# Order of exponentials and transposed copies on ScalarE in the attention stage of a two-layer block

### What does this kernel compute?

```python
def one_block(args):
    q_blk, c_blk, b = args
    q_pos = N_META + b * BLOCK + jnp.arange(BLOCK)
    sb = jnp.einsum('bqhd,bkhd->bhqk', q_blk, k) * scale
    sb = sb + c_blk[..., None] - cum[:, :, None, :]
    sb = jnp.where(k_pos[None, :] <= q_pos[:, None], sb, NEG_INF)
    pb = jax.nn.softmax(sb, axis=-1)
    return jnp.einsum('bhqk,bkhd->bqhd', pb, v)
```

### What does the change do?

In each step of ScalarE's loop the exponentials of item n now stand ahead of the copies of the transposed probabilities of item n-2. No instruction is added or removed, and the waits inside the two functions are as they were.

```diff
             for n in range(len(ITEMS) + 3):
+                if n < len(ITEMS):
+                    exps(n)
                 if 2 <= n < len(ITEMS) + 2:
                     take_turned(n - 2)
-                if n < len(ITEMS):
-                    exps(n)
                 if n >= 3:
                     take_mixed(n - 3)
```

### What does the profiler show before the change?

One profiled execution on the slowest core, in us unless ns is written; L12 is line 12 of the kernel. 1 busy time (PEld: TensorE's weight loads), 2 busy tenths in 40 slices (PEclk: granted clock), 3 DMA queues, 4 the chain that ended last, 5 costly groups with the idle time before them and its releaser, 6 DMA issues.

```text
span 3434.3 us, 37298 instructions
## 1 busy us (share of the span) xinstructions
PE 2880.8 (84%) x13340; PEld 2018.4 (59%) x13340; DVE 1811.9 (53%) x3718; ACT 956.0 (28%) x1587; POOL 1062.0 (31%) x722
## 2 busy tenths in 40 slices
PE   5999889999898998999889897777877787778776
PEld 4967779999566886778867673333333333333222
DVE  1046143310656553146932335777777777777765
ACT  2245333322556225233453321111111111111100
POOL 2310224443000001344413343444434344444332
PEclk9989989999899999999999998999999999999999
DMA  3200112223211001221122238999999999999998
GB/s 112 75 24 1 50 55 87 90 91 95 92 62 44 1 1 56 88 89 56 33 91 86 80 99 326 395 394 391 410 404 400 401 405 404 394 395 409 400 400 340
DMA packets 115454, 671.84 MB, mean 196 GB/s; under 512 B 16376, under 2 KB 17656, under 8 KB 49152
## 3 DMA queue, kind: packets, MB, share of 16 engines
q0 software_dynamic: 73728, 536.90, 38.2%
q1 hardware_dynamic: 31536, 114.83, 10.7%
q10 hardware_dynamic: 10064, 18.43, 1.6%
HBM read 663.79 MB, written 6.32 MB: 195 GB/s over the span
## 4 chain that ended last, share of the span: by engine, by line
PE 44%; issue 24%; DMA 14%; DVE 13%; ACT 3%; POOL 2%; DVEq 0%; ACTq 0%; PEldq 0%; POOLq 0%; PEld 0%
PE ps L929 14%; DMA arena<-in_experts,arena 13%; PE ps L396 8%; PE ps L397 8%; PE ps L398 8%; POOL ring_r L1957 2%; DVE arena L1933 1%; PE ps L537 1%; PE ps L567 1%; DVE arena L1785 1%; PE ps L565 1%; DVE arena L1938 1%; DVE arena L1784 1%; DVE arena L1767 1%; DVE arena L1893 1%
## 5 line engine op out<-in xcount | busy, mean ns | idle before, releaser
L929 PE MATMUL ps<-arena 128*128 128x512 f32 x2048 | 976.0, 630 | 325.3 <-DVE arena L1938 323.7
L1957 POOL TENSOR_TENSOR ring_r<-ring,w_hi 128x1024 fp32r<-128x1024 f32 x191 | 470.4, 2463 | 1485.8 <-ACT w_hi L955 1299.5
L929 PEld LDWEIGHTS ps<-arena 128*128 128x128 f32 x2048 | 398.5, 201 | 896.2 <-DVE arena L1938 452.2
L1995 POOL DMA_INDIRECT arena<-in_experts,arena x512 | 549.4, 1073 | 803.8 <-PE ps L929 748.9
L1933 DVE SCALAR_TENSOR_TENSOR arena<-arena,ring 128x1024 f32<-128x1024 f32 x512 | 619.0, 1224 | 267.1 <-DMA arena<-in_experts,arena 238.5
L396 PE MATMUL ps<-n_hi,w_hi 128*128 128x264 f32 (+1 forms) x1744 | 590.2, 338 | 58.1 <-DVE small L1544 15.4
L398 PE MATMUL ps<-n_hi,ring_r 128*128 128x264 f32 (+1 forms) x1744 | 580.4, 333 | 0.0
L396 PEld LDWEIGHTS ps<-n_hi,w_hi 128*128 128x128 f32 x1744 | 333.9, 191 | 115.2 <-issue 42.0
L955 ACT ACTIVATE w_hi<-ring 128x1024 fp32r<-128x1024 f32 x171 | 181.1, 1059 | 654.5 <-PE ps L398 645.4
L1411 ACT ACTIVATE hgel<-hdot 128x2 f32<-128x2 f32 x256 | 52.4, 204 | 1112.7 <-DVE arena L1933 1112.7
L397 PE MATMUL ps<-slot_r,w_hi 128*128 128x512 f32 x896 | 359.4, 401 | 0.0
(11 more groups left out here) (327 smaller groups left out, 4033.3 us busy)
## 6 DMA issues: line engine op xcount, KB each, us to landing
ring<-in_weights SPq DMA_DIRECT2D x215, 512.0 KB, 3.5
arena<-in_experts,arena POOLq DMA_INDIRECT x512, 12.9
arena<-low_rest ACTq DMA_DIRECT2D x2, 2048.0 KB, 11.0
h_all<-in_xT ACTq DMA_DIRECT2D x1, 2112.0 KB, 16.3
h_rest<-h_all ACTq DMA_DIRECT2D x1, 2048.0 KB, 7.1
low_rest<-slot_r ACTq DMA_DIRECT2D x1, 2048.0 KB, 7.4
h_all<-h_rest ACTq DMA_DIRECT2D x1, 2048.0 KB, 8.5
out<-w_hi_f SPq DMA_DIRECT2D x4, 512.0 KB, 7.6
```

Source lines behind the costliest of these rows:

```text
L929: last = mm(ps[:, yb + half, :], diag[:, j, :], uv[:, j, D + half * 512:D + half * 512 + 512], start=False, stop=False)
L1957: g_.tensor_tensor(ring_r[:, n % RING], ring[:, n % RING], w_hi[:, n % PAIR].bitcast(F32), ALU.subtract).then_inc(w_ready, 1)
L1995: g_.indirect_dma_start(uv[:, n % UV, :], None, experts, bass.IndirectOffsetOnAxis(ap=idxu[:, n // PAIRS, e:e + 1], axis=0)).then_inc(uv_i ...
```

### How fast was the old version?

| what | value |
|---|---|
| time, median of 3 runs | 3433.58 us (3430.13 to 3436.11) |
| time of the profiled execution | 3436.11 us |
| span of its profile | 3434.3 us |
| TensorE busy | 2880.8 us (84%) |
| VectorE busy | 1811.9 us (53%) |
| ScalarE busy | 956.0 us (28%) |
| GpSimd busy | 1062.0 us (31%) |
| attention stage within the span | from 209.5 us to 366 us |

### What was predicted before the run?

TensorE was taken to set the attention stage's pace; delays of 4.4 us (three tiles), 6 us (one and two) and 13.2 us (four) summed to about 24 us, giving 3458 us, range 3446 to 3474, slower with chance 0.90.

### Faster or slower?

Change in run time: +0.75%.

The changed kernel takes 3456.46 us (median of 4 runs, 3454.31 to 3462.76) against 3432.34 us of the kernel before on the same chip (median of 4 runs, 3430.13 to 3436.11): 24.1 us more, a ratio of 1.0075 with a 95% interval of 1.0059 to 1.0090. The profiled execution took 3460.46 us with a span of 3458.6 us, 24.3 us more than the span before. TensorE and VectorE run the same instructions in the same order as before; only ScalarE's order differs.

The account below looks back on a forecast made before the run.

Parts of the forecast that it names:

- TensorE sets the pace: Attention stage: TensorE bounds it; ScalarE idles 46.3 us waiting for transposes, and copies put behind the exponentials start later while TensorE waits.
- Three tiles: Attention stage, items with three tiles: late copies delay TensorE's next transposes by 1.1 us per pair, four pairs 4.4 us.
- One and two tiles: Attention stage, smaller items: the same delay estimated at 1 us per pair with two tiles, 0.5 us with one, together 6 us.
- Four tiles: Attention stage, items with four tiles: TensorE's weighing released at 340.75 instead of 337.44, 3.3 us later; four pairs 13.2 us.
- The clock "may add some us": TensorE in the attention stage: longer idling may lower its clock in places and add some us, no size given.
- The way to the other side: Attention stage: TensorE absorbs lateness with scores, earlier exponentials save a few us in first, small items; about 3430 us; faster 0.04.
- The stage ends later, and nothing behind it makes that good: End of the attention stage: nothing behind it absorbs the delay, since the engines meet there; no separate size given.

### Why was the prediction right, and where its terms were not?

The main cause is shown. The kernel took 24.1 us more because ScalarE works in a fixed order, and the change put copies for which TensorE waits behind exponentials that become ready only later. Most of it hangs on a single copy of 0.36 us, that of the fourth tile's transposed probabilities. With this copy alone put ahead of the exponentials again, and the weighing (the product of probabilities and values on TensorE) made to wait for it alone, the kernel took 3438.9 us instead of 3456.5 us. By estimate 3.8 us of that gain come from the narrower wait: TensorE idled 2.1 us in all ahead of the weighing, and 5.9 us in the kernel before. (The stage handles items, each a block of queries, a pair of heads and one of the two kinds of attention; an item of the full kind sees one to four tiles of keys, and items with four tiles make up the last block.)

The forecast was 3458 us, within 3446 to 3474, and slower; the time was 3456.5 us. Its direction and its mechanism hold. Two of its terms were too large, and a third effect, which made up for them, stood in the text without a price, so that the closeness of the sum is partly luck.

**TensorE sets the pace and ScalarE has time to spare, yet its order matters.** Right. ScalarE was busy for 28% of the span before, and its busy time did not grow (956.0 us before, 951.0 us after). What the change moved is when ScalarE waits: 46.3 us of waiting for transposes fell to 2.5 us, and 12.8 us of waiting for row maxima rose to 76.4 us.

**Three tiles: 1.1 us for each of four pairs (an item of the windowed kind and one of the full kind), 4.4 us in all.** Right. The stretch of the stage in which items of the full kind have three tiles grew from 31.27 us to 35.54 us, 4.27 us; 0.95 us of this came from the last block behind it, as the stretch took 32.22 us with the new order in that block alone. In its middle the period of a pair grew from 8.43 us to 9.44 us, TensorE idling 0.85 us before the transposes of the second half. The delay did come round once per pair, through weighing, scores and row maximum to the next exponentials of the same kind.

**One and two tiles: an estimate of 6 us together, 2 us and 4 us.** Too much: together they added 0.84 us. Two tiles cost 2.33 us (28.52 us to 30.85 us, at full clock both times). With one tile TensorE idled 2.1 us where it had had no gap, close to the estimate, but the stretch became 1.49 us shorter (26.73 us to 25.24 us), as its granted clock was 0.97 instead of 0.80. Whether the new order raised that clock is open: two executions of the old order had 0.80 and 0.86 there, four of the new 0.95 to 0.97.

**Four tiles: 3.3 us for each of four pairs, 13.2 us.** The size of one wait was right, the count was not. TensorE's longest wait for the fourth tile's copy rose from 1.5 us to 4.7 us, 3.2 us more. But only three pairs have exponentials of the next pair ahead of their copies; the copies of the last pair come when no item is left. The waits for that copy rose from 5.9 us to 15.4 us, 9.5 us in all. One wait of 1.7 us ahead of the transposes makes it 11.2 us. The lateness comes to 11.07 us in another way, as the difference of two executions of the last block at the same granted clock of 0.92: 45.39 us with the old order in that block, 56.46 us with the new order and TensorE's waits filled with spare matmuls.

**The clock "may add some us".** It added about 7 us in the profiled executions, the second largest term, and the sum left it out. With waits of 4.7 us in three steps, the granted clock of the last block fell from 0.83 to 0.74, and the weighing's first matmul, which ran in 0.67 us, took 1.19 us. With spare matmuls in the waits, which changed nothing of the copies' lateness, the clock was 0.92 and the kernel took 3446.4 us, 10.1 us less. The clock cost the new order 11.6 us in the last block and the old order 4.7 us in its profiled execution; the 7 us are the difference.

**The way to the other side: TensorE absorbs the lateness with scores, and the first, small items gain.** It did not carry. The scores of the next item already stood ahead of the transposes in TensorE's order and were done by the time the copies came; the stretch of the 16 meta tokens grew by 0.72 us. Only the stretch with one tile became shorter, at the higher clock told above.

**The stage ends later, and nothing behind it makes that good.** Right. The stage grew by 23.79 us and the span by 24.3 us. By the medians the new order in the last block alone cost 17.6 us and in all other blocks alone 6.1 us, together nearly the whole.

What stays open is how far the clock of a single execution may be relied on. The old order had 0.83 in the last block in one execution and, behind a slightly different start, 0.92 in another; and in the execution at 0.83 the clock fell although TensorE waited at most 1.5 us at a time for a copy. The split into 11 us of lateness and 7 us of clock rests on one profiled execution of each kernel; with the old order at 0.92 the clock's part would be 11.6 us.

### What carries over to other kernels?

On an engine that runs its instructions in order, put first what another engine waits for and what is ready first; a low busy share says nothing about the cost of a wrong order. To price an exchange, take from the timeline when the inputs of the instruction that moves ahead become ready, add its length, and ask who waits for the instruction behind it and how often; count the turns at which both really occur. Where the waiting engine is TensorE, price also the matmuls behind the wait at the lower clock.

### What did the runs show of the hardware that was not expected?

In the last block, where TensorE idled up to 4.7 us at a time for ScalarE's copies, its granted clock was 0.74, a mean over stretches at its two levels of 1.2 and 2.4 GHz; with spare matmuls (2.74 us in the step shown) in three of these waits it was 0.92. Each of the three idle waits of 4.7 us was followed by a weighing matmul of 1.19 us; with the spare matmuls ahead, and 2.03 us left idle, the same matmul took 0.69 us all three times. That work was free: it ended 2.03 us before the weighing could start, and the kernel became 10.1 us faster with work added.
